# Whole rows of x, all of q inside u, and half a table and a scan on GpSimd, in an eight-core hybrid block

## The chip, the cores and the metric

The kernel runs as one program on the 8 NeuronCores of one Trainium2 chip. The metric is the device time of one execution in microseconds, that of the slowest core. Each core works on 64 of the 512 tokens with all weights, so every core streams the whole set of weights from HBM.

## The reference

```python
h = rms_norm(x, norm1_g)
proj = h @ w_in                       # u, q, k, v, gate_a, gate_b
y_a = s5_mixer(u, ...)                # scan of a complex diagonal system, 64 groups of 64 states
y_b = sink_window_attention(q, k, v, sinks)
merged = gate_a * (y_a @ w_a) + gate_b * (y_b @ w_b)
x = x + merged @ w_o
h2 = rms_norm(x, norm2_g)
x = x + (silu(h2 @ w_gate) * (h2 @ w_up)) @ w_down
return rms_norm(x, normf_g)

# in s5_mixer, z and the output y_a:
_, _, h_re, h_im = lax.associative_scan(combine, (ar, ai, x_re, x_im), axis=1)
y = einsum(c_re, h_re) - einsum(c_im, h_im) + d_skip * ug
z = gelu(y);  return z * sigmoid(z @ w_glu + b_glu)
```

D_MODEL is 2048, D_FF 5632, the sequence 512 tokens, everything in float32. The scan runs over the whole sequence, so a core needs the state at its first token. It computes u for the 448 tokens before its own too, folds them into that state through tables of powers of the system's eigenvalues, and scans only its own 64.

## The kernel before

**u.** The first 90 us compute u = x w_u for 512 tokens in 16 steps over k. Each k has 24 matmuls of 512 columns (line 979): a high part of x times a high part of w, high times low, low times high, into all 8 PSUM banks. ACT makes the high parts (lines 488 and 494 to 496), the squares (499) and the copy `xg` for the later matmuls (501). DVE makes the low parts in place (lines 696 and 702) and adds the squares (707), and between these it doubles the first table of powers (`double`, lines 345 to 348). x and w_u come in eight groups of one to four k. For each group SP issues x in two transfers (lines 402 and 403): 448 tokens before the core's own (1792 B a row and k), and its own 64 (256 B), which land in front.

**The last k.** It runs tile by tile. After four of the eight tiles PE does `stream("q0", 0, 1)`, the first quarter of q, then the sums of squares (lines 1045 to 1049), from which DVE and ACT make the scales `rs`. The other tiles follow.

**Steps.** From there each engine walks the one list `ORDER` and does its own part of every step. "g1:0-1" is the first quarter of a job: two weight units of 1 MB, 16 matmuls of 512 columns (line 1001). "turn g0" evicts and transposes a job's block. The steps of the scan are:
- `power1`: the second half's table of powers, 16 groups, on DVE, 33 instructions (line 784 on).
- `tab0` to `tab7`: transposes of the table on PE (1131), copied to `v_t` by ACT. `past0` to `past7`: matmuls of the past's u with it (1145), reduced by DVE (771 to 776).
- `bu0` to `bu7`: the own tokens' input. POOL builds `u_bd` (458), PE multiplies (1120), ACT evicts into `own` (563).
- `spread0` and `spread1`: POOL copies powers into `a_dup` (435, 438).
- `join`, `scan`, `entry` and `fix`, for each half 0 and 1, all on DVE: fold the past (804 to 806), scan eight steps of eight blocks (`complex_add`, lines 156 to 159), chain the blocks, and add their entries.
- `y0`, `y1`: the outputs (1191), then gelu into `zz`, which the GLU job `l0` reads.
- `scores`, `exps`, `probs`, `values`, `yb`: the attention (1156, 851, 1164, 1172), read by the jobs b0 and b1.

In `ORDER` before, scan0 to fix0 and then scan1 to fix1 stand behind one another between the g and b jobs; "g3:1-2" stands ahead of "scores", and "probs" behind "g3:2-4".

**Weight ring.** Units load into a ring of 16 slots that grows to 19 and more. `load` (lines 361 to 395) waits until the slot's former unit is used (`BEFORE`), and some slots wait for other tiles that lie on them (k_done, past_seen, y_done, zz_ready). From unit 54 (the first of w_a) on, line 388 also waits until the unit three before has landed. SP issues strictly in the order of units. Unit 54's predecessors 50 to 53 are w_l.

Of the kernel before, what the change touches and what calls it, by code (L numbers as in the profile page):

```python
# [176 lines left out]
def build(nc, x_t, weights, lam_p, b_p, c_p, vecs_p, sinks_p, ident_p, bias_p, u_s, out_t):  # L177
    with ExitStack() as ctx:
# [181 lines left out]
        def _(sp):  # L360
# [37 lines left out]
            for g, (k0, n, _, _) in enumerate(GROUPS):  # L398
# [23 lines left out]
        def _(pool):  # L422
            v = nc.gpsimd
            v.memset(ones[:, :], 1.0).then_inc(ones_ready, 1)
# [16 lines left out]

            for step in ORDER:
                if step == "kv":
# [5 lines left out]
                    spread(0)  # L449
                elif step.startswith("bu"):  # L450

                    ct = int(step[-1])
                    if ct == 0:
                        pool.wait_ge(ut_ready, 1)
                        pool.wait_ge(mask_ready, 1)
                    elif ct >= 2:
# [1 line left out]
                    v.tensor_tensor(u_bd[ct % 2][:, :, :], u_turned[:, ct:ct + 1, :].to_broadcast([P, GT, TOK]),
                                    mask[:, :].unsqueeze(2).to_broadcast([P, GT, TOK]), ALU.mult).then_inc(bd_ready, 1)
# [13 lines left out]
        def _(act):  # L473
# [8 lines left out]
            for k in range(KT):  # L482
                g = GROUP_OF[k][0]
                act.wait_ge(x_here[g], 32)
# [823 lines left out]
```

## Time and profile before

| | |
|---|---|
| median of 3 runs | 724.04 us (723.8 to 724.71) |
| profiled execution | 730.18 us |
| its span, slowest core (6) | 728.4 us |
| spans of the cores | 720.7 to 728.4 us |
| granted TensorE clock, means | 0.871 to 0.889 |
| busy: PE, DVE, ACT, POOL | 602.2, 200.9, 107.5, 22.7 us |
| moved by DMA | 236.65 MB, mean 325 GB/s |

The busy shares mix three stages: u (to 100 us), the mixers (to about 320 us) and the feed-forward part with w_o (to the end). Each is to be read by itself, and so are the spells in which the DMA engines move less than elsewhere. One span is one execution on one core; the eight cores' spans differ by 8 us.

### The profile page before, as it was taken

The page shows a single profiled execution, that of the slowest core. Times are in us where ns is not written, and L with a number is a line of the kernel's source. Part 1 is how long each engine was busy: PE and PEld are TensorE (multiplying, and loading weights), DVE is VectorE, ACT ScalarE, POOL GpSimd, SP SyncE. Part 2 cuts the span into 40 slices and gives each one's busy share as a digit, 9 for nine tenths or more (in the row PEclk, how much of TensorE's full clock was granted, in tenths as well). Part 3 has the DMA queues.
Part 4 walks back from the last instruction along what each step waited for, and adds up shares of the span by engine and source line. Part 5 has one row for each costly group of instructions (what it writes and reads, how often), then busy time and mean ns, then how long its engine had stood idle before and what let it go on. Part 6 is the DMA issues. An engine that isn't in the chain of part 4 may idle for free.

```text
span 728.4 us, 7766 instructions; the slowest of 8 cores (720.7 to 728.4 us)
## 1 busy us (share of the span) xinstructions
PE 602.2 (83%) x3173; PEld 281.9 (39%) x3173; DVE 200.9 (28%) x421; ACT 107.5 (15%) x196; POOL 22.7 (3%) x35
## 2 busy tenths in 40 slices
PE   9999999999979288998987787777787777878664
PEld 7888847534434123332242222222222222224332
DVE  4987411599999711000000000000000000000001
ACT  5544441242121000011010000000000000001000
POOL 0000003032010000000000000000000000000000
PEclk9999999999989789887787778979777888788999
DMA  8999999999997999999999999999999999999995
GB/s 226 283 262 338 342 345 319 337 338 343 341 328 260 321 315 322 339 343 338 345 338 337 339 343 342 338 340 338 343 344 328 336 344 340 348 341 327 338 336 170
DMA packets 44754, 236.65 MB, mean 325 GB/s; under 512 B 6416, under 2 KB 15760, under 8 KB 17840
## 3 DMA queue, kind: packets, MB, share of 16 engines
q1 hardware_dynamic: 43648, 233.85, 96.1%
q10 hardware_dynamic: 864, 1.72, 0.7%
q0 software_dynamic: 208, 0.59, 0.4%
q8 instruction: 25, 0.41, 0.2%
q14 instruction: 9, 0.07, 0.0%
HBM read 235.56 MB, written 0.52 MB: 324 GB/s over the span
## 4 chain that ended last, share of the span: by engine, by line
DMA 54%; PE 30%; DVE 13%; issue 1%; ACT 1%; SPq 0%; DVEq 0%
DMA ring<-w_d 19%; DMA ring<-w_U 17%; DMA ring<-w_G 17%; PE acc L1001 14%; PE side L979 6%; DVE tmp L156 3%; PE turn L979 3%; PE acc L979 3%; DVE own L157 2%; DVE own L159 2%; PE side L1145 1%; DVE power L345 1%; DVE b_tmp L346 1%; DMA w_raw<-w_u 1%; PE side L1131 1%
## 5 line engine op out<-in xcount | busy, mean ns | idle before, releaser
L1001 PE MATMUL acc<-ring,xg 128*64 128x512 f32 x1024 | 272.7, 683 | 53.5 <-DMA ring<-w_U 52.2
L1001 PEld LDWEIGHTS acc<-ring,xg 128*64 128x64 f32 x1024 | 84.9, 153 | 219.8 <-issue 218.6
L944 DVE SCALAR_TENSOR_TENSOR s_c<-s_b,turn 128x256 f32<-128x256 f32 x11 | 4.6, 421 | 237.8 <-ACT s_b L637 237.8
L1001 PE MATMUL acc<-ring,m_t 128*64 128x512 f32 x176 | 49.8, 720 | 15.4 <-DMA ring<-w_d 13.9
L1005 PE MATMUL acc<-ring,m_t 128*64 128x256 f32 x352 | 44.5, 399 | 20.0 <-DMA ring<-w_d 19.8
L1005 PEld LDWEIGHTS acc<-ring,m_t 128*64 128x64 f32 x352 | 25.1, 141 | 38.7 <-DMA ring<-w_d 26.3
L1001 PEld LDWEIGHTS acc<-ring,m_t 128*64 128x64 f32 x176 | 15.5, 159 | 48.9 <-issue 47.2
L1001 PE MATMUL acc<-ring,mrg 128*64 128x512 f32 x128 | 33.0, 681 | 1.5 <-DVE mrg L934 1.5
L906 DVE SCALAR_TENSOR_TENSOR g_sb<-acc,resid 128x256 f32<-128x256 f32 (+1 forms) x3 | 1.5, 514 | 116.8 <-PE acc L1001 63.9
L546 ACT ACTIVATE g_sb<-acc,col 128x512 f32<-128x512 f32 x11 | 7.6, 686 | 159.8 <-PE acc L1001 158.1
L696 DVE TENSOR_TENSOR w_low<-w_raw,wk_hi 128x1024 fp32r<-128x1024 f32 x16 | 19.6, 1225 | 17.9 <-ACT wk_hi L496 15.7
L1225 PEld LDWEIGHTS turn<-ident,g_sb 128*128 128x128 f32 x100 | 11.1, 146 | 25.6 <-issue 17.9
L1225 PE MATMUL turn<-ident,g_sb 128*128 128x128 f32 x100 | 17.7, 302 | 3.4 <-ACT g_sb L546 2.9
L979 PE MATMUL side<-w_low,xk_hi 128*128 128x512 f32 x64 | 20.2, 391 | 0.1
L979 PE MATMUL side<-wk_hi,xk_hi 128*128 128x512 f32 x64 | 20.1, 391 | 0.0
L979 PE MATMUL side<-wk_hi,x_low 128*128 128x512 f32 x64 | 20.0, 389 | 0.0
L1001 PEld LDWEIGHTS acc<-ring,mrg 128*64 128x64 f32 x128 | 10.1, 153 | 22.7 <-issue 21.0
L1001 PE MATMUL acc<-ring,ya 128*64 128x512 f32 x64 | 15.9, 654 | 2.2 <-DVE ya L926 2.2
L496 ACT ACTIVATE wk_hi<-w_raw 128x1024 fp32r<-128x1024 f32 x15 | 15.7, 1049 | 5.8 <-DMA w_raw<-w_u 5.8
L488 ACT ACTIVATE xk_hi<-x_raw,vecs 128x512 fp32r<-128x512 f32 x16 | 11.6, 722 | 33.1 <-PE side L979 33.0
L1001 PE MATMUL acc<-ring,yb 128*64 128x512 f32 x64 | 14.4, 597 | 0.7 <-ACT yb L600 0.7
L156 DVE TENSOR_TENSOR tmp<-tmp,a_dup 128x512 f32<-128x512 f32 (+1 forms) x30 | 14.2, 473 | 0.9
(224 smaller groups left out, 545.8 us busy)
## 6 DMA issues: line engine op xcount, KB each, us to landing
ring<-w_G SPq DMA_DIRECT2D x44, 1024.0 KB, 9.2
ring<-w_U SPq DMA_DIRECT2D x44, 1024.0 KB, 9.1
ring<-w_d SPq DMA_DIRECT2D x43, 1024.0 KB, 9.2
ring<-w_g SPq DMA_DIRECT2D x32, 1024.0 KB, 18.8
ring<-w_o SPq DMA_DIRECT2D x16, 1024.0 KB, 9.6
ring<-w_q SPq DMA_DIRECT2D x8, 1024.0 KB, 20.2
ring<-w_b SPq DMA_DIRECT2D x8, 1024.0 KB, 23.4
ring<-w_a SPq DMA_DIRECT2D x8, 1024.0 KB, 9.3
```

The costliest lines, as they stand in the source:

```text
L156: mine(v.tensor_tensor(t, prev.unsqueeze(2).to_broadcast(shape), a.unsqueeze(1).to_broadcast(shape), ALU.mult))
L157: mine(v.tensor_tensor(into, cur, t[:, :, 0], ALU.add))
L159: return v.tensor_tensor(by_part, by_part, t[:, :, 1].rearrange("p n (r g) -> p n r g", r=2)[:, :, ::-1, :], ALU.add)
L345: mine.count(v.tensor_tensor(power[:, gs, :, new], power[:, gs, :, old], a_re, ALU.mult))
L488: run(xk_hi[k % 2][:, :], x_of(x_raw, k), ACT.Copy, scale=vecs[:, k:k + 1]).then_inc(xhi_ready, 1)
L496: run(w_hi, w_of(w_raw, k), ACT.Copy).then_inc(whi_ready, 1)
L546: run(g_sb[nb % 2][:, :], acc[nb % 2][:, :], ACT.Copy, scale=scale).then_inc(g_ready, 1)
L696: v.tensor_tensor(w_of(w_low, k), w_of(w_raw, k), wk_hi[k % 2][:, :].bitcast(F32).rearrange("p (c n) -> p c n", n=P), ALU.subtract).then_i ...
L979: return mm(u_bank[i][:, :], x, w, start=start, stop=stop)
L1001: ins = mm(acc[nb % 2][rows, :], still[job[0]][:, k, :], k_tiles(ring[PLACE[us[e]]], NB)[:, j, :], **flags)
L1005: ins = mm(acc[nb % 2][rows, 0:NB // 2], still[job[0]][:, k, :], w, **flags)
L1225: ins = flip(turned_into[:, i], g_sb[nb % 2][:, P * i:P * i + P], ident[:, :])
```

## The change

It does five things.
1. SP fetches each group of x in one transfer of whole rows, 512 tokens, the core's own last. The high part is laid out with the own tokens first (two ACTIVATEs in place of one), the low part of the first and last 64 tokens goes to a tile of its own (`x_lo0`, two DVE instructions in place of one), and the matmuls take their columns accordingly.
2. The whole of q0 runs inside the last k, ahead of the sums of squares; `kv` comes before `u_turn`.
3. POOL doubles the first 8 of the 16 groups of the second table (step "tab1"), DVE the other 8; PE's tab4 and tab5 wait for POOL's half alone.
4. POOL does scan1, join1 and entry1. The first two u_bd move to its step "kv". The sign of `c_pad` moves from POOL to ACT.
5. `ORDER` is written anew around this.

```diff
-ORDER = ["q0:0-1", "q0:1-4", "u_turn", "kv", "tab0", "g0:0-1", "turn q0", "past0", "tab1", "g0:1-2", "past1", "tab2", "g0:2-3", "past2", "tab3",
-         "g0:3-4", "past3", "b_turn", "power1", "g1:0-1", "turn g0", "bu0", "bu1", "g1:1-2", "bu2", "bu3",
-         "g1:2-3", "bu4", "bu5", "scan0 1-4", "g1:3-4", "bu6", "bu7", "spread1", "scan0 4-8", "join0", "g2:0-1", "turn g1",
-         "tab4", "g2:1-2", "past4", "tab5", "entry0", "g2:2-3", "past5", "tab6", "fix0 0-2", "g2:3-4", "past6", "tab7", "bias",
-         "fix0 2-4", "g3:0-1", "turn g2", "past7", "g3:1-2", "scores", "exps", "fix0 4-8", "g3:2-4", "probs", "scan1 1-4",
-         "skip", "values", "yb", "scan1 4-8", "b0:0-1", "turn g3", "join1", "y0", "entry1", "b0:1-2", "fix1 0-4", "b1:0-1",
-         "turn b0", "fix1 4-8", "b1:1-2", "y1", "l0:0-1", "turn b1", "l0:1-2"]
+ORDER = ["q0:0-4", "kv", "u_turn", "tab0", "g0:0-1", "turn q0", "past0", "tab1", "g0:1-2", "past1", "tab2", "g0:2-3", "past2", "tab3",
+         "g0:3-4", "past3", "b_turn", "power1", "bu0", "bu1", "g1:0-1", "turn g0", "bu2", "bu3", "g1:1-2", "tab4", "scan0 1-4", "bu4", "bu5",
+         "g1:2-3", "past4", "tab5", "scan0 4-8", "bu6", "bu7", "spread1", "g1:3-4", "past5", "tab6", "join0", "entry0", "scan1", "g2:0-1",
+         "turn g1", "past6", "tab7", "bias", "g2:1-2", "past7", "join1", "entry1", "fix0 0-2", "g2:2-3", "scores", "exps", "fix0 2-4", "g2:3-4",
+         "g3:0-1", "turn g2", "fix0 4-8", "probs", "g3:1-2", "skip", "values", "yb", "g3:2-4", "y0", "fix1 0-4", "b0:0-1", "turn g3", "b0:1-2",
+         "b1:0-1", "turn b0", "fix1 4-8", "b1:1-2", "y1", "l0:0-1", "turn b1", "l0:1-2"]
...
-                sp.dma_start(x_raw[g][:, :, TOK:], x_t[:, k0:k0 + n, 0:T - TOK]).then_inc(x_here[g], 16)
-                sp.dma_start(x_raw[g][:, :, 0:TOK], x_t[:, k0:k0 + n, T - TOK:]).then_inc(x_here[g], 16)
+                sp.dma_start(x_raw[g][:, :, :], x_t[:, k0:k0 + n, :]).then_inc(x_here[g], 16)
...
+                elif step == "tab1":
+
+                    pool.wait_ge(tab_done, 4)
+                    pool.wait_ge(dup_ready, 8)
+                    m = HP // 2
+                    mine(v.tensor_copy(power[:, 0:m, :, POS - 2], lam[:, 8:10, HP:HP + m].rearrange("p r g -> p g r")))
+                    for n in (1, 2, 4, 8, 16, 32, 64):
+                        wide = min(m, P // n)
+                        for g0 in range(0, m, wide):
+                            double(v, mine, p_pool, n, g0, g0 + wide)
+                    v.memset(col[:, 2:3], 0.0).then_inc(power_low, 1)
...
+                elif step == "scan1":
+
+                    pool.wait_ge(own_in, 8)
+                    pool.wait_ge(dup_ready, 16)
+                    by_four = p_pool[:, :].rearrange("p (n q w) -> p n q w", q=2, w=2 * HP)
+                    for s in range(1, L):
+                        for m in (0, MO // 2):
+                            ms = slice(m, m + MO // 2)
+                            mine(complex_add(v, mine, own[1][:, s, ms], own[1][:, s - 1, ms], a_dup[:, 1, 0], MO // 2, by_four))
+                elif step == "join1":
+
+                    pool.wait_ge(past_ready, 8)
+                    join(v, mine, 1, p_pool)
+                elif step == "entry1":
+
+                    enter(v, mine, 1, p_pool, entry1_ready)
...
-                run(xk_hi[k % 2][:, :], x_of(x_raw, k), ACT.Copy, scale=vecs[:, k:k + 1]).then_inc(xhi_ready, 1)
+                run(xk_hi[k % 2][:, TOK:], x_of(x_raw, k)[:, 0:T - TOK], ACT.Copy, scale=vecs[:, k:k + 1])
+                run(xk_hi[k % 2][:, 0:TOK], x_of(x_raw, k)[:, T - TOK:], ACT.Copy, scale=vecs[:, k:k + 1]).then_inc(xhi_ready, 1)
...
-                    mine(v.tensor_copy(power[:, :, :, POS - 2], lam[:, 8:10, HP:].rearrange("p r g -> p g r")))
+                    mine(v.tensor_copy(power[:, HP // 2:, :, POS - 2], lam[:, 8:10, HP + HP // 2:].rearrange("p r g -> p g r")))
                     for n in (1, 2, 4, 8, 16, 32):
-                        double(v, mine, b_tmp, n, 0, HP)
-                    for g0 in (0, HP // 2):
-                        double(v, mine, b_tmp, 64, g0, g0 + HP // 2)
+                        double(v, mine, tmp, n, HP // 2, HP)
+                    for g0 in (HP // 2, HP * 3 // 4):
+                        double(v, mine, tmp, 64, g0, g0 + HP // 4)
...
-                            stream("q0", 0, 1)
+                            stream("q0", 0, KT // UK)
...
-                    pe.wait_ge(power_ready, 1 + ct // 4)
+                    pe.wait_ge(*((power_ready, 1) if ct < 4 else (power_low, 1) if ct < 6 else (power_ready, 2)))
```

With the new order the planner gives slots in another order too: the first b1 unit takes the new slot 18 (which waits for past7), and the four w_l units take the slots of g3:0, g3:1 (twice) and g3:2.

## Rows read from the trace of the kernel before

**Rows 1.** The page, parts 2 and 4: GB/s in 40 slices; the chain.

```profile
GB/s 226 283 262 338 342 345 319 337 338 343 341 328 260 321 315 322 339 343 338 345 338 337 339 343 342 338 340 338 343 344 328 336 344 340 348 341 327 338 336 170
...
DMA 54%; PE 30%; DVE 13%; issue 1%; ACT 1%; SPq 0%; DVEq 0%
```

**Rows 2.** Waits of SP's queue, 190 to 235 us: total, times, longest.

```profile
SPq L388 <- DMA ring<-w_l: 27.4, 3, 21.7
```

**Rows 3.** DMA packets of 20 to 60 us, then of 60 to 90 us.

```profile
DMA packets 8183, 11.22 MB, mean 281 GB/s; under 512 B 1682, under 2 KB 6845, under 8 KB 7869
...
DMA packets 1399, 10.22 MB, mean 341 GB/s; under 512 B 153, under 2 KB 153, under 8 KB 153
```

**Rows 4.** Windows: busy us of PE, PEld, DVE, ACT, POOL, clock, DMA share, GB/s.

```profile
20.00:40.00 20.00, 20.00 (x90) 16.58 (x89) 19.52 (x41) 9.27 (x15) 0.00 (x0) 1.00 0.98 289
40.00:60.00 20.00, 20.00 (x90) 16.58 (x89) 17.46 (x29) 9.94 (x16) 0.00 (x0) 1.00 0.95 272
```

**Rows 5.** Groups by form, 10 to 90 us: busy, mean ns, idle before.

```profile
L696 DVE TENSOR_TENSOR w_low<-w_raw,wk_hi 128x1024 fp32r<-128x1024 f32 x15 | 18.4, 1225 | 15.9 <-ACT wk_hi L496 15.7
...
L488 ACT ACTIVATE xk_hi<-x_raw,vecs 128x512 fp32r<-128x512 f32 x15 | 10.8, 722 | 33.0 <-PE side L979 33.0
```

**Rows 6.** SP's timeline, the tile w_l, and the issues of out_t.

```profile
199.24 5.80 SPq L390 DMA_DIRECT2D ring<-w_l  x4
226.84 21.79 SPq L390 DMA_DIRECT2D ring<-w_a  x8
...
DMA to landing us min/median/max: 24.2/27.9/30.6
...
out_t<-xo SPq DMA_DIRECT2D x2, 256.0 KB, 2.2
```

**Rows 7.** PE's timeline: start, length, line, instruction, idle before.

```profile
201.03 7.09 PE L1001 MATMUL acc<-ring,xg 128*64 128x512 f32 x32
213.29 1.97 PE L1164 MATMUL side<-ident,prob 128*128 128x128 f32 x8 [5.17 <-DVE prob L851]
```

**Rows 8.** DVE's timeline, the first instructions of the steps that count.

```profile
143.11 0.69 DVE L771 TENSOR_TENSOR prods<-side,bb 128x512 f32<-128x512 f32 x1 [2.93 <-PE side L1145]
...
145.64 0.18 DVE L784 COPY power<-lam 128x32 f32<-128x32 f32 x1
...
165.03 0.69 DVE L156 TENSOR_TENSOR tmp<-own,a_dup 128x512 f32<-128x512 f32 x1
...
176.94 0.27 DVE L804 TENSOR_TENSOR tmp<-past,a_dup 128x64 f32<-128x64 f32 x1
...
181.86 0.22 DVE L156 TENSOR_TENSOR tmp<-tmp,a_dup 128x64 f32<-128x64 f32 x1
...
186.84 0.69 DVE L771 TENSOR_TENSOR prods<-side,bb 128x512 f32<-128x512 f32 x1
...
201.21 1.29 DVE L839 TENSOR_TENSOR score<-side,bias 128x512 f32<-128x512 f32 x2 [0.16 <-PE side L1156]
...
204.27 0.68 DVE L156 TENSOR_TENSOR tmp<-tmp,a_dup 128x512 f32<-128x512 f32 x1
...
211.57 0.17 DVE L849 TENSOR_TENSOR den<-den,sink_e 128x8 f32<-128x8 f32 x1
```

**Rows 9.** POOL's and DVE's timelines: u_bd alone, and beside the power table.

```profile
126.21 1.17 POOL L458 TENSOR_TENSOR u_bd<-u_turned,mask 128x256 f32<-128x256 f32 x2
...
156.67 1.40 POOL L458 TENSOR_TENSOR u_bd<-u_turned,mask 128x256 f32<-128x256 f32 x1 [0.15 <-PE side L1120]
...
152.36 1.22 DVE L345 TENSOR_TENSOR power<-power 128x1024 f32<-128x1024 f32 x1
...
156.08 1.52 DVE L345 TENSOR_TENSOR power<-power 128x1024 f32<-128x1024 f32 x1
157.52 1.63 DVE L346 TENSOR_TENSOR b_tmp<-power 128x1024 f32<-128x1024 f32 x1
```

**Rows 10.** One window, columns as in rows 4.

```profile
213.00:219.00 6.00, 5.01 (x20) 2.79 (x21) 5.69 (x12) 1.90 (x4) 0.00 (x0) 0.63 1.00 341
```

More of the change, by code:

```diff
@@ L200, in build @@
         wk_hi = [at(f"wk_hi{i}", [P, HALF], kb, F32R) for i, kb in enumerate((176.5, 170.5))]
+        x_lo0 = [at(f"x_lo0_{i}", [P, P], 206.5 + i / 2, F32R) for i in range(2)]
         bs_t = at("bs_t", [P, GP, GC], 180.5)
@@ L449, in _ @@
                     spread(0)
+                    pool.wait_ge(ut_ready, 1)
+                    pool.wait_ge(mask_ready, 1)
+                    for ct in range(2):
+                        own_rows(ct)
+                elif step == "tab1":
[8 more added lines that the diff above has]
+                    v.memset(col[:, 2:3], 0.0).then_inc(power_low, 1)
@@ L450, in _ @@
                 elif step.startswith("bu"):
                     ct = int(step[-1])
[L453 to L456, printed above, removed]
+                    if ct >= 2:
                         pool.wait_ge(bu_done, ct - 1)
[L458 to L459 removed]
+                        own_rows(ct)
@@ L597, in _ @@
                             ).then_inc(pt_ready, 1)
+                elif step == "skip":
+                    act.wait_ge(c_here, 16)
+                    run(c_pad[:, 1], c_pad[:, 1], ACT.Copy, scale=-1.0).then_inc(c_ready, 1)
                 elif step == "yb":
@@ new lines, in _ @@
+                elif step == "join0":
+                    dve.wait_ge(past_ready, 4)
+                    dve.wait_ge(dup_ready, 8)
+                    join(v, mine, 0, tmp)
+                elif kind == "scan0":
+                    dve.wait_ge(own_in, 4)
+                    dve.wait_ge(dup_ready, 8)
+                    for s in range(*map(int, rest.split("-"))):
+                        mine(complex_add(v, mine, own[0][:, s], own[0][:, s - 1], a_dup[:, 0, 0], MO, scratch(MO)))
+                elif step == "entry0":
+                    enter(v, mine, 0, tmp, entry_ready)
+                    dve.wait_ge(entry_ready, 1)
@@ L976, in u_part @@
                 j, n = TILES[i]
-                x = (xk_hi[k % 2][:, :] if hi_x else x_of(x_low, k))[:, P * j:P * j + P]
+                if hi_x:
+                    x = xk_hi[k % 2][:, P * j:P * j + P]
+                else:
+                    x = x_of(x_low, k)[:, P * j - TOK:P * j + TOK] if j else x_lo0[k % 2][:, :]
                 w = wk_hi[k % 2][:, NB * n:NB * n + NB] if hi_w else w_of(w_low, k)[:, 4 * n:4 * n + 4, :]
@@ L1047, in _ @@
                                 mm(out_[rows, P + 5:P + 6], own_sq, ones[:, 0:1], start=True, stop=True)
-                            for j in range(QT):
-                                ins = mm(out_[:, P + j:P + j + 1], sq_all[:, P * j:P * j + P], ones[:, 0:1],
+                            for e, part in enumerate((own_sq, sq_all[:, 0:TOK])):
+                                mm(out_[64 * e:64 * e + 64, P:P + 1], part, ones[:, 0:1], start=True, stop=True)
+                            for j in range(1, QT):
+                                ins = mm(out_[:, P + j:P + j + 1], sq_all[:, P * j - TOK:P * j + TOK], ones[:, 0:1],
                                          start=True, stop=True)
```

83 lines of the change are left out of this document (40 added, 43 removed).

## The prediction

> **What bounds the kernel now.** I read the page first: the bytes moved per slice and the chain that ended last [rows 1]. The reader is to see that nearly every slice moves 320 to 348 GB/s, and that from about 320 us to the end the chain is weight transfers. 236.65 MB at some 342 GB/s is 692 us of a 728.4 us span. So the time is the transfers plus what they lose. The slices with the largest loss are the first three, the one at 218 to 236 us and the last. Next the waits of SP's own queue: it stood 21.7 us at one weight load, behind the landing of a w_l unit [rows 2]. From the first w_a unit on, line 388 lets only three units be under way; before that SP runs as far ahead as ring slots come free. A microsecond on PE, DVE, ACT or POOL therefore counts only if it frees a slot too late for the queue, and a microsecond of transfer counts in full, until the queue runs dry.
>
> **x as whole rows.** Removed: 8 transfers, 2048 pieces of 256 B and their 128 completions; 1792 B pieces become 2048 B. Two stretches give a price per packet. 20 to 60 us: 8183 packets, 11.22 MB [rows 3], at busy shares of 0.98 and 0.95 [rows 4], that is 16 engines x 38.6 us = 618 engine-us. 60 to 90 us: 1399 packets, 10.22 MB [rows 3], full, 480 engine-us. Two equations in ns per packet and us per MB give 13.6 ns and 45.1 us. 2176 packets x 13.6 ns / 16 = 1.85 us. If the k-tiles of a group also fuse to one piece, 3200 packets give 2.7 us. Bounds: nothing, and all that the two stretches lack, (342 - 289)/342 x 20 + (342 - 272)/342 x 20 = 7.2 us. I take **-2.0 us**.
>
> The price on the engines: per k one more ACTIVATE and one more DVE instruction. ACT stood 33.0 us waiting for PE ahead of line 488, DVE 15.9 us ahead of line 696 [rows 5]. 16 more instructions of 0.2 us (a 128x64 on DVE [rows 8]) to 0.4 us (half an xk_hi [rows 5]) are 3 to 6 us on each, inside that; nothing on PE. If that cover failed, PE would slip by some 3 us in u, and the weight queue would not notice, as it then holds many units.
>
> **All of q ahead of the sums; u_turn behind kv.** PE does the same matmuls in another order. rs comes some 11 us later, so ACT's evictions do too; kv's 7.5 us now stand in front of the u_turn that needs them. Slots of q come free sooner. Nothing, or a few tenths off PE alone.
>
> **The moved matrix work on DVE.** The place that decides is the new order "turn g2, fix0 4-8, probs, g3:1-2": PE reads g3's second quarter only after probs, and probs stands in DVE's queue behind all of fix0. Before, g3 was read at 201 us, ahead of probs [rows 7]. How long is DVE's queue? Up to past3 at 143.1 nothing moves on PE. Then, from the starts of consecutive steps [rows 8]: past3 2.5; power1, of 19.4 us before, for half the groups (half of 1024 columns saves 0.53, 1.22 [rows 9] against 0.69, and I take half of that for 512 columns and so on; 6.3 in all) 13.1; scan0, seven steps in 11.9; past4 to 7, 4 x 2.5 = 10.1; join0 2.4 (what remains of 4.9 after a past); entry0 5.0; fix0, eight steps, 13.6; scores 3.1. Sum 61.7, so fix0 ends at 204.8, probs' numbers are there 1.7 later (211.6 to PE's 213.3), PE's transposes take 1.8 and g3:1 3.6: **211.9 us**. scan1, join1 and entry1 are off DVE, but stand behind this point, so they don't bring it forward.
>
> **The same work on POOL.** Added there: 44 instructions for the table, 42 for scan1, 30 for join1 and entry1, all with two SBUF operands, beside a DVE that does the same. The trace has that pairing only in u_bd. Alone, a 128x256 takes 0.59 us (1.17 for two); beside DVE's power table one takes 1.40, and DVE's 1.22 us instruction took 1.52 and 1.63 [rows 9]. So each one costs DVE 0.3 to 0.4 us, take 0.35, about as much time as it takes work away. Until fix0 ends: some 26 of that size (6 of the table, 6 u_bd, 14 of scan1; the rest of the table runs before DVE's) x 0.35 = 9.1; 28 of half the size x 0.18 (estimate, by columns) = 5.0; 30 small x 0.1 (estimate) = 3.0; 17.1 us. DVE's past and scores steps (13.2 of 61.7) read PSUM or one operand, and I count them free: x 0.79 = **13.4 us**. Bounds: 0, if POOL slips between DVE's instructions, and 17 or more. POOL's own length (some 54 us alone, up to twice that in company) ends near 205 to 220 us, about when fix1 can start.
>
> The Trainium skill, page "SBUF — State Buffer", section "Who interferes with whom", says that a VectorE instruction with two SBUF inputs and a GpSimd instruction that reads SBUF hold one port in turn, and that the loser fully blocks. That speaks against the change. The rows show a part of the block only (0.35 of 0.59 us); what the whole would give is the last rival.
>
> **New waits.** POOL has u_bd 2 to 7 queued behind its table half, and PE's bu2 and tab4 wait for that. The table starts after tab1 on PE, near 128 us; seven blocks of two 256 and two 128 columns at 0.59 and 0.39 (the latter an estimate between the rows of 0.59 and POOL's short ones) are 13.7, sixteen short ones 5: it ends near 148, and bu2 is wanted near 151. Twice as slow in company it would end at 165; most of it has no DVE beside it, since DVE waits for PE there, so I take 148 to 154 and at most 3 us of PE time, which the DVE queue hides. DVE waits for entry1 ahead of fix1, behind which stand probs' successors only: the b-job's read of turn and y1. The sign of c_pad on ACT, some 1 us, stands between two evictions and holds nobody. The first b1 unit now waits until past7 has been read, near 190 to 200 us; the queue then still holds work to 208 us.
>
> **Where it meets the queue.** By the new order of units, the second w_l unit takes a slot that g3:1 frees. The first w_l unit was issued at 199.2 and landed 24.2 later, at 223.4; the second let SP go on at 226.8 [rows 6]. With x 2.0 faster the queue would be empty at 221.4 in place of 223.4. A load takes 1.4 us to its first bytes (256 KB in 2.2 us [rows 6], less 0.8 of transfer), so the unit must be issued by 220.0. At 211.9 there are 8 us to spare. With 13.4 us of contention, probs comes at 219.9. PE has then idled over 8 us; before, after 5.2 us idle, it ran at a granted 0.63 over 213 to 219 us [rows 7, 10], nearer 1.2 than 2.4 GHz, and I add 1.3 us: g3:1 ends 219.9 + 1.8 + 3.6 + 1.3 = 226.6. The unit lands at 226.6 + 1.4 + 3.1 = 231.1, against 226.8: +4.3. The fourth needs g3:2, at 226.6 + 3.8 (skip, values, yb) + 3.6 = 234.0, while the queue wants it at 232.8: +1.2. The 2.0 us of x are eaten, since the queue waits for PE whatever it gained. **+5.5 us.** The path to zz doesn't decide: y1 comes late as well, but the slots it frees are asked for at 260 us and later.
>
> **Rivals.** (a) Forecast: contention empties the ring, 729.5. (b) The other side: POOL fits between. It decides at 8 us of delay on DVE, 60% of my count. For it: the 0.35 is from six instructions, the small ones may cost nothing. Then the queue never runs dry and x is paid out: 722.0. (c) Both about cancel, delay near 9 us: 724. (d) The full lock: DVE stands still for POOL's whole instructions, (26 x 0.59 + 28 x 0.39 + 30 x 0.25) x 0.79 = 26.5 us, which makes the unit 13 us later again: some 742. The durations of the smaller ones are estimates between POOL's 0.59 and its short ones.
> The lock as the Trainium skill's page "SBUF — State Buffer" has it is (d); the rows so far bear it out in kind and not in size.
>
> **Numbers.** The profiled execution took 730.18 us (span 728.4); the median of the runs is 724.04, 6 less. The sums shift both alike: 724.04 + 5.5 = **729.5**. Chances: (a) 0.50, (b) 0.32, (c) 0.13, (d) 0.05. A measurement of this kernel can tell about 0.2% (1.4 us) from no change. Faster 0.32, same 0.13, slower 0.55. Signs are mixed, so the likeliest case's own range is 726 to 735; the whole range goes from (b) with 3 us of x, 721.0, to (a) with all 17 us and a slow clock, 737.0.
>
> **What would show it.** Right: DVE's 512-column instructions in scan0 and fix0 above 0.69 us, PE idle 8 us or so ahead of the probs transposes, probs at 218 to 222 us, a slice of DMA near 215 to 232 us well below 300 GB/s, and SP waiting for PE at the w_l loads. x right: slices two and three at 300 GB/s or more with fewer packets under 512 B. Wrong: probs before 214 us and no dip; or PE waiting for the table at tab4 or bu2, which would empty the ring near 170 us already; or a first 60 us that gains more than 3 us.

## The result, and the profile after

| | before | after |
|---|---|---|
| median | 724.0 us (723.8 to 724.71, 4 runs) | 736.18 us (734.76 to 738.12, 4 runs) |
| ratio, 95% interval | | 1.0168 (1.0143 to 1.0193) |
| profiled execution | 730.18 us, span 728.4 | 736.63 us, span 734.8 |
| busy DVE, POOL | 200.9, 22.7 us | 189.2, 73.3 us |

The kernel is 12.2 us slower. The forecast was 5.5 us slower, 729.5; the time lies inside its whole range (721 to 737), at the upper end, and just outside the range of its likeliest case (726 to 735).

The page of after, parts 2 to 4: GB/s in 40 slices, packets, the chain. They answer to [rows 1].

```profile
GB/s 231 304 311 333 345 291 343 339 291 279 247 258 326 332 336 322 343 341 329 339 337 339 338 341 339 343 342 341 342 339 339 346 334 344 334 347 341 341 342 173
DMA packets 41555, 236.65 MB, mean 322 GB/s; under 512 B 4240, under 2 KB 11536, under 8 KB 14512
...
DMA 57%; PE 30%; DVE 10%; issue 1%; ACT 1%; SPq 1%; DVEq 0%
```

A slice is 18.4 us. Slices two and three rose from 283 and 262 to 304 and 311, which is x. Slices nine to twelve, 147 to 220 us, fell from 338, 343, 341, 328 to 291, 279, 247, 258. There the 12 us went, and more.

The same in windows, core 7 of after: us, busy us (instructions) of PE, PEld, DVE, ACT, POOL, then clock, DMA share, GB/s. The first two answer to [rows 4].

```profile
20.00:40.00 20.00, 20.00 (x89) 16.52 (x88) 19.52 (x45) 10.51 (x20) 0.00 (x0) 1.00 1.00 305
40.00:60.00 20.00, 20.00 (x90) 16.56 (x89) 18.17 (x34) 10.29 (x19) 0.00 (x0) 1.00 0.99 322
...
160.00:180.00 20.00, 18.34 (x165) 9.18 (x162) 19.17 (x32) 7.31 (x14) 15.75 (x25) 1.00 0.71 260
180.00:200.00 20.00, 9.02 (x93) 5.06 (x92) 18.00 (x39) 1.09 (x2) 15.61 (x28) 0.70 0.74 247
200.00:220.00 20.00, 13.14 (x82) 5.34 (x78) 17.76 (x34) 4.46 (x19) 11.83 (x30) 0.84 0.82 263
220.00:240.00 20.00, 19.65 (x134) 8.88 (x136) 7.05 (x14) 3.45 (x5) 0.00 (x0) 0.86 0.92 326
```

PE is busy 9.0 and 13.1 us of two windows, DVE 18.0 and 17.8: TensorE stands and waits for VectorE, the DMA share is 0.71 to 0.82, and for long stretches no unit is asked for. SP's own waits say the same, here for 185 to 204 us and then for 212 to 228 us (total, times, longest). Before, over 190 to 235 us, its longest wait was for a landing [rows 2]; now these are waits for PE to use a unit up. (A total can be longer than its window, as a wait that reaches into it counts whole.)

```profile
SPq L414 <- PE acc L1049: 24.3, 2, 17.1
...
SPq L414 <- PE acc L1049: 16.6, 2, 14.1
```

PE's timeline of after. The weight lines are the four quarters of g1 (the first, third and fourth are shown), g2:0, g2:1, then g2:2 behind past7, and g3:1 behind probs. The last two lines answer to [rows 7].

```profile
148.42 3.65 PE L1049 MATMUL acc<-ring,xg 128*64 128x512 f32 x16
...
160.95 3.65 PE L1049 MATMUL acc<-ring,xg 128*64 128x512 f32 x16
...
168.36 3.65 PE L1049 MATMUL acc<-ring,xg 128*64 128x512 f32 x16
...
173.90 3.65 PE L1049 MATMUL acc<-ring,xg 128*64 128x512 f32 x16
...
181.91 3.65 PE L1049 MATMUL acc<-ring,xg 128*64 128x512 f32 x16
...
196.54 1.98 PE L1195 MATMUL side<-u_past,v_t 128*64 128x64 f32 x32 [10.98 <-DVE prods L836]
198.27 5.30 PE L1049 MATMUL acc<-ring,xg 128*64 128x512 f32 x16
...
220.35 1.97 PE L1214 MATMUL side<-ident,prob 128*128 128x128 f32 x8 [6.88 <-DVE prob L896]
222.25 5.27 PE L1049 MATMUL acc<-ring,xg 128*64 128x512 f32 x16
```

The same weight lines in the kernel before, which the forecast did not lay beside the new order: g1:0, g1:3, g2:1, g2:2.

```profile
145.01 3.65 PE L1001 MATMUL acc<-ring,xg 128*64 128x512 f32 x16
...
161.97 3.65 PE L1001 MATMUL acc<-ring,xg 128*64 128x512 f32 x16
...
172.47 3.65 PE L1001 MATMUL acc<-ring,xg 128*64 128x512 f32 x16
...
178.01 3.65 PE L1001 MATMUL acc<-ring,xg 128*64 128x512 f32 x16
```

Every quarter is later: g1:0 by 3.4 us, g1:3 by 6.4, g2:1 by 9.4, g2:2 by 20.3, the last because PE stood 11 us at past7. g2:2 then took 5.3 us instead of 3.65, at a granted clock of 0.68 (198.27 to 203.5 us) after the idle spell. What past7 waited for stands in VectorE's queue: join0 and entry0, whose first instructions are these, and behind them past6's products, from 195.0 us on.

```profile
180.83 0.52 DVE L366 TENSOR_TENSOR tmp<-past,a_dup 128x64 f32<-128x64 f32 x1
...
185.86 0.36 DVE L155 TENSOR_TENSOR tmp<-tmp,a_dup 128x64 f32<-128x64 f32 x1
```

### The profile page after: what moved, and what is told of

The parts are those of the page before. It is cut to its first block, busy times and chain, and to the rows that moved or that the text cites. A ratio compares the mean times of both kernels' runs of the same rounds, so it can differ in the third digit from the quotient of the medians.

```text
span 734.8 us, 7861 instructions; the slowest of 8 cores (730.2 to 734.8 us)
## 1 busy us (share of the span) xinstructions
PE 574.4 (78%) x3175; PEld 278.7 (38%) x3175; DVE 189.2 (26%) x386; ACT 111.5 (15%) x213; POOL 73.3 (10%) x152
## 2 busy tenths in 40 slices
DMA packets 41555, 236.65 MB, mean 322 GB/s; under 512 B 4240, under 2 KB 11536, under 8 KB 14512
## 4 chain that ended last, share of the span: by engine, by line
DMA 57%; PE 30%; DVE 10%; issue 1%; ACT 1%; SPq 1%; DVEq 0%
DMA ring<-w_U 19%; DMA ring<-w_d 19%; DMA ring<-w_G 17%; PE acc L1049 13%; PE side L1027 5%; PE turn L1027 3%; PE acc L1027 3%; DVE tmp L155 2%; DMA w_raw<-w_u 2%; DVE own L156 1%; DVE own L158 1%; PE side L1195 1%; PE side L1241 1%; PE turn L1275 1%; DVE power L346 1%
## 5 line engine op out<-in xcount | busy, mean ns | idle before, releaser
L1049 PE MATMUL acc<-ring,xg 128*64 128x512 f32 x1024 | 253.9, 642 | 77.0 <-DMA ring<-w_U 75.5
L1049 PEld LDWEIGHTS acc<-ring,xg 128*64 128x64 f32 x1024 | 82.1, 146 | 230.3 <-issue 229.0
L1049 PE MATMUL acc<-ring,m_t 128*64 128x512 f32 x176 | 47.0, 682 | 20.5 <-DMA ring<-w_d 19.0
L1049 PE MATMUL acc<-ring,mrg 128*64 128x512 f32 x128 | 27.9, 594 | 1.5 <-DVE mrg L979 1.5
L1195 PE MATMUL side<-u_past,v_t 128*64 128x64 f32 x256 | 9.8, 234 | 12.6 <-DVE prods L836 12.6
L1275 PE MATMUL turn<-ident,g_sb 128*128 128x128 f32 x100 | 16.6, 287 | 3.7 <-ACT g_sb L601 3.2
L542 ACT ACTIVATE xk_hi<-x_raw,vecs 128x448 fp32r<-128x448 f32 x16 | 10.7, 668 | 34.3 <-PE side L1027 33.0
L1195 PEld LDWEIGHTS side<-u_past,v_t 128*64 128x64 f32 x256 | 9.4, 149 | 16.7 <-issue 16.7
## 6 DMA issues: line engine op xcount, KB each, us to landing
ring<-w_b SPq DMA_DIRECT2D x8, 1024.0 KB, 11.7
```

The costliest lines, as they stand in the source:

```text
L542: run(xk_hi[k % 2][:, TOK:], x_of(x_raw, k)[:, 0:T - TOK], ACT.Copy, scale=vecs[:, k:k + 1])
L1049: ins = mm(acc[nb % 2][rows, :], still[job[0]][:, k, :], k_tiles(ring[PLACE[us[e]]], NB)[:, j, :], **flags)
L1195: ins = mm(out_[64 * h:64 * h + 64, n0:n0 + QT * GC], v_t[:, g, r, 64 * h:64 * h + 64], u_past[ct // 4][:, :, c0:c0 + GC], start=True, sto ...
L1275: ins = flip(turned_into[:, i], g_sb[nb % 2][:, P * i:P * i + P], ident[:, :])
```

## The experiments

**Theory.** Two points hold back the ring, both at the end of VectorE's queue: past7 (which finds join0 and entry0 ahead of it) and probs (which finds fix0 ahead of it). VectorE is late at both because GpSimd works beside it. Units that one late point holds back can't be made up before the next, so the later point covers the earlier one. **Rivals:** the order of the steps alone starves the ring; the two engines' contention costs time in any order; probs alone is to blame, as forecast; each dry stretch counts for itself.

These runs were on two other chips of the kind, where the kernel before took 733.7 to 734.6 us; the kernel after was repeated on the first of the two and took 743.22. The kernels "entry0 later", "probs last", "order of before, again" and "the same, x in two" ran on the second. So ratios to the kernel before on the same chip are compared; times 724 they are on the scale of the first table. Most intervals are 0.3 to 0.45% to either side, so two kernels have to differ by some 4 us to be told apart by their times; smaller differences below rest on the windows. "Lost" is (340 - GB/s) / 340 x 20 us, added over the four windows from 160 to 240 us, each the mean of the 8 cores of one execution.

| kernel | ratio (95%) | GB/s 0-60 | 160-180 | 180-200 | 200-220 | 220-240 | lost, us |
|---|---|---|---|---|---|---|---|
| before (first chip) | 1 | 273 | 330 | 337 | 329 | 324 | 2.3 |
| after (first chip) | 1.0168 (1.0143 to 1.0193) | 289 | 261 | 252 | 287 | 298 | 15.5 |
| after, again | 1.0157 (1.0118 to 1.0195) | 281 | 268 | 257 | 275 | 300 | 15.2 |
| x in two transfers | 1.0136 (1.0088 to 1.0184) | 268 | 289 | 254 | 277 | 307 | 13.7 |
| g2 forward | 1.0174 (1.0112 to 1.0237) | 281 | 275 | 323 | 314 | 201 | 14.5 |
| g1 forward | 1.0125 (1.0080 to 1.0170) | 280 | 269 | 259 | 305 | 302 | 13.2 |
| entry0 later | 1.0139 (1.0092 to 1.0187) | 281 | 270 | 322 | 332 | 204 | 13.7 |
| probs last | 1.0106 (1.0061 to 1.0151) | 281 | 257 | 261 | 275 | 337 | 13.5 |
| both moves | 1.0020 (0.9991 to 1.0049) | 279 | 276 | 322 | 336 | 332 | 5.6 |
| no second scan | 1.0028 (0.9986 to 1.0071) | 280 | 252 | 313 | 337 | 335 | 7.2 |
| order of before | 0.9975 (0.9940 to 1.0010) | 281 | 317 | 338 | 334 | 322 | 2.9 |
| order of before, again | 0.9982 (0.9952 to 1.0011) | 281 | 313 | 339 | 333 | 314 | 3.6 |
| the same, x in two | 1.0014 (0.9983 to 1.0045) | 268 | 320 | 338 | 333 | 318 | 3.0 |
| before, x alone | 0.9987 (0.9958 to 1.0016) | 280 | 336 | 334 | 335 | 320 | 2.0 |

**After, again.** No edit.

> The kernel after, unchanged, on the chip of this group of runs, as the measure for the others of the group. Both theories: 1.014 to 1.019 of the kernel before. If a kernel that runs on another chip than the first comparison has another ratio, the others of the group are read against this one.

1.0157: the same ratio on the second chip. The others are read against this one.

**The order of before, with all three parts of the change.**

```diff
-         "g0:3-4", "past3", "b_turn", "power1", "bu0", "bu1", "g1:0-1", "turn g0", "bu2", "bu3", "g1:1-2", "tab4", "scan0 1-4", "bu4", "bu5",
...
+         "g0:3-4", "past3", "b_turn", "power1", "g1:0-1", "turn g0", "bu0", "bu1", "g1:1-2", "bu2", "bu3",
+         "g1:2-3", "bu4", "bu5", "scan0 1-4", "g1:3-4", "bu6", "bu7", "spread1", "scan1", "scan0 4-8", "join0", "g2:0-1", "turn g1",
+         "tab4", "g2:1-2", "past4", "tab5", "entry0", "g2:2-3", "past5", "tab6", "fix0 0-2", "g2:3-4", "past6", "tab7", "bias",
+         "fix0 2-4", "g3:0-1", "turn g2", "past7", "g3:1-2", "scores", "exps", "fix0 4-8", "g3:2-4", "probs",
...
```

> All three parts of the change as after (x whole, all of q ahead of the sums, GpSimd's half table and second scan), but the steps between b_turn and y1 in the order of before, with the second scan's steps in the places they had. GpSimd's share of the work and its overlap with VectorE stay. Theory (the dry ring comes from quarters of g1 and g2 put behind tab, past and bu): each quarter of g1 and g2 is reached within a few us of before, no stretch between 150 and 205 us falls under 300 GB/s for long, only x's gain is left: 720 to 723 us. Rival (the contention of GpSimd and VectorE starves the ring in any order): 728 us or more.

0.9975, that is 722.2 on the first chip's scale, 13 us less than after with the same work on the same engines. Windows of it, core 2:

```profile
160.00:180.00 20.00, 20.00 (x143) 9.20 (x144) 19.01 (x32) 7.09 (x14) 16.60 (x28) 1.00 1.00 328
180.00:200.00 20.00, 16.14 (x138) 8.80 (x136) 18.97 (x38) 3.21 (x6) 14.84 (x25) 0.83 1.00 332
200.00:220.00 20.00, 15.48 (x114) 7.58 (x110) 15.41 (x30) 4.56 (x20) 11.73 (x30) 0.91 0.99 335
```

POOL is as busy beside DVE as in after (16.6, 14.8, 11.7 us against 15.8, 15.6, 11.8), and the DMA share is 0.99 to 1.00. VectorE is slowed by it too: the instruction of entry0 that takes 192 ns without GpSimd's scan, and 577 in after, took 581 here (core 7).

```profile
L157 DVE TENSOR_TENSOR tmp<-own,tmp 128x32 f32<-128x32 f32 x7 | 4.1, 581 | 0.2
```

PE still waits for VectorE here and there, but with quarters ahead of the waits, so nobody lacks a slot. The rival that contention costs time in any order falls.

**The second scan left out**, in the order of after. On GpSimd the arithmetic of scan1, join1 and entry1 is not done.

```diff
-                    by_four = p_pool[:, :].rearrange("p (n q w) -> p n q w", q=2, w=2 * HP)
-                    for s in range(1, L):
...
-                    join(v, mine, 1, p_pool)
...
-                    enter(v, mine, 1, p_pool, entry1_ready)
+                    v.memset(entry1[:, :, :], 0.0).then_inc(entry1_ready, 1)
```

> The kernel after, with the arithmetic of the second scan, of its join and of its entry left out on GpSimd (entry1 is filled with zeros; the second half of the scan's values is therefore not computed); order of the steps, waits and the half power table as after. Theory (GpSimd slows VectorE, and the late entry0 and probs starve the ring): with GpSimd idle from 170 us on, join0 and entry0 take their 2.4 and 5.0 us of before instead of 5.0 and 9.2, past7 and probs come 8 to 12 us sooner, the ring's dry stretch at 195 to 215 us shrinks to a few us, and the time is 723 to 727 us. Rival (the order of the steps alone starves the ring): 733 us or more.

1.0028, 726.0 on the first scale, 9.3 us less than after. So the order alone does not make the loss either. In the median of the cores past7 came 8.8 us sooner than in after, again (186.9 against 195.7), and probs 9.9 us (209.7 against 219.6), both as expected. Two windows of core 2, PE's line at past7, and two of VectorE's groups (busy, mean ns):

```profile
160.00:180.00 20.00, 20.00 (x174) 10.19 (x172) 19.07 (x36) 7.83 (x15) 6.44 (x10) 1.00 0.75 261
180.00:200.00 20.00, 16.80 (x154) 8.45 (x152) 17.26 (x50) 1.68 (x3) 0.31 (x1) 0.91 0.99 311
```

```profile
190.91 1.15 PE L1189 MATMUL side<-u_past,v_t 128*64 128x64 f32 x32 [3.20 <-DVE prods L830]
```

```profile
L155 DVE TENSOR_TENSOR tmp<-tmp,a_dup 128x64 f32<-128x64 f32 x7 | 1.6, 225 | 0.2
L156 DVE TENSOR_TENSOR tmp<-own,tmp 128x32 f32<-128x32 f32 x7 | 1.3, 192 | 0.2
```

PE waits 3.2 us at past7 in place of 11.0, VectorE's small instructions are back at 225 and 192 ns, and the loss is nearly gone from 180 us on (2.0 of the 7.2 us). What stays is 160 to 180 us, 252 GB/s: that dip comes from the order. Against the kernel before, the order costs 2 us by itself, with 3 to either side, and the contention nothing that can be told; together they cost 11 to 12 us.

**One late point at a time.** First g2's quarters each one place forward, so that PE uses units up while it would wait:

```diff
-         "turn g1", "past6", "tab7", "bias", "g2:1-2", "past7", "join1", "entry1", "fix0 0-2", "g2:2-3", "scores", "exps", "fix0 2-4", "g2:3-4",
+         "turn g1", "g2:1-2", "past6", "tab7", "bias", "g2:2-3", "past7", "join1", "entry1", "fix0 0-2", "g2:3-4", "scores", "exps", "fix0 2-4",
```

> The kernel after with each quarter of g2 from the second on one place further ahead: g2:1 before past6, g2:2 before past7, g2:3 before scores. TensorE then uses units up while VectorE is still in join0 and entry0, in place of waiting 11 us at past7 with nothing taken. probs and g3:1 stay where they are. Theory of the last dip: g2:2 begins 10 us sooner, the fall to 252 GB/s at 180 to 200 us shrinks, but the two w_l units are still freed at 222 to 227 us: within 1.5 us of the kernel after. Theory of the sum: (340 - 252) x 20 / 340 = 5.2 us of it come back, 4 to 5 us less than the kernel after.

1.0174, no gain. Core 2:

```profile
180.00:200.00 20.00, 10.68 (x102) 5.75 (x100) 18.00 (x39) 1.09 (x2) 15.94 (x29) 0.79 0.99 329
200.00:220.00 20.00, 10.52 (x66) 4.48 (x62) 17.79 (x35) 4.46 (x19) 11.79 (x30) 0.76 0.92 302
220.00:240.00 20.00, 19.30 (x132) 8.81 (x134) 7.41 (x14) 3.44 (x5) 0.00 (x0) 0.85 0.64 204
```

The dip at 180 to 200 us is filled (252 to 323 GB/s over the cores) and opens again at 220 to 240 us (298 to 201), of the same size: the w_l units still wait for g3:1 behind probs. Each dry stretch counting for itself would have given 4 to 5 us less than after, 1.009 to 1.010, which lies below the interval (1.0112 to 1.0237), so that theory falls.

Then join0 and entry0 behind past7:

```diff
-         "g1:2-3", "past4", "tab5", "scan0 4-8", "bu6", "bu7", "spread1", "g1:3-4", "past5", "tab6", "join0", "entry0", "scan1", "g2:0-1",
-         "turn g1", "past6", "tab7", "bias", "g2:1-2", "past7", "join1", "entry1", "fix0 0-2", "g2:2-3", "scores", "exps", "fix0 2-4", "g2:3-4",
+         "g1:2-3", "past4", "tab5", "scan0 4-8", "bu6", "bu7", "spread1", "g1:3-4", "past5", "tab6", "scan1", "g2:0-1",
+         "turn g1", "past6", "tab7", "bias", "g2:1-2", "past7", "join0", "entry0", "join1", "entry1", "fix0 0-2", "g2:2-3", "scores", "exps", "fix0 2-4", "g2:3-4",
```

> The kernel after with join0 and entry0 behind past7; probs stays ahead of g3:1. Of the two late points only the one at past7 is gone; VectorE's queue to the end of fix0 is as long as in after, so probs comes at 219 to 223 us. Theory: the fall at 180 to 200 us goes and one at 200 to 240 us takes its place; within 2 us of the kernel after, ratio 1.013 to 1.019. Rival (past7 alone makes the loss): ratio 1.000 to 1.006.

1.0139. The same picture from VectorE's side: 322 and 332 GB/s up to 220 us, then 204. past7 alone is not to blame.

Then probs behind g3:2-4:

```diff
-         "g3:0-1", "turn g2", "fix0 4-8", "probs", "g3:1-2", "skip", "values", "yb", "g3:2-4", "y0",
+         "g3:0-1", "turn g2", "g3:1-2", "fix0 4-8", "g3:2-4", "probs", "skip", "values", "yb", "y0",
```

> The kernel after with g3:1-2 ahead of fix0 4-8 and probs behind g3:2-4, as in the kernel before; join0 and entry0 stay where after has them, so TensorE still waits some 11 us at past7. Of the two late points only the one at probs is gone. Theory (two points at which units are held, one behind the other, and the later covers the earlier): g3:1 no longer ends at 227 us but near 217, yet the units that past7 held back at 196 us are late all the same; 0 to 5 us less than the kernel after, ratio 1.009 to 1.017. Rival (probs alone makes the loss, as the forecast had it): as the kernel with both moves, ratio 1.000 to 1.005.

1.0106. The last dip is gone (337), those of past7 stay (261, 275). 7.7 us of the loss remain without probs in the way, with 3.3 to either side, so probs alone, the forecast's mechanism, is not to blame either. The size is rough: two of the four executions took 740 us and two 747.

Both moves together:

> The kernel after with join0 and entry0 of VectorE behind past7 (so that past6 and past7 find VectorE free) and with g3:1-2 ahead of fix0 4-8, probs behind g3:2-4: TensorE waits for VectorE neither ahead of g2:2 nor ahead of g3:1. GpSimd's work and the order up to spread1 stay as after, so the fall at 160 to 180 us stays. Theory of the last dip: what counted is gone, the time is 7 to 12 us less than the kernel after, 724 to 729 us on the first chip's scale (ratio 1.000 to 1.007). Theory of the sum: only the 160 to 180 us dip is left, 4.6 us, less 2.8 us of x: ratio 1.002 to 1.006. Rival (GpSimd and VectorE's contention acts on the transfers themselves): no change to the kernel after.

1.0020, 9.9 us less than after. Alone the moves give 1.3 and 3.7 us, together 9.9. The intervals are too wide to show by the times alone that this is more than the sum. The windows say it more clearly: each move alone leaves 13.6 and 13.5 of 15.2 us lost, both leave 5.6. Core 2:

```profile
160.00:180.00 20.00, 18.32 (x169) 9.17 (x164) 19.18 (x32) 7.33 (x14) 15.82 (x25) 1.00 0.82 272
180.00:200.00 20.00, 18.73 (x165) 8.63 (x160) 16.02 (x36) 1.09 (x2) 17.34 (x35) 1.00 0.99 329
200.00:220.00 20.00, 8.66 (x34) 3.17 (x36) 17.73 (x37) 4.46 (x19) 8.92 (x24) 0.66 1.00 334
```

POOL works as much as ever, and from 200 to 220 us PE is busy 8.7 us only; the DMA share is 1.00 all the same. PE's idle time costs nothing where it stands ahead of a quarter that nobody waits for. The 160 to 180 us dip is left, as without the second scan, and both kernels end 0.4 to 0.5% above the order of before, some 3 us. That is the best estimate of the order's own price; the intervals overlap.

**g1's quarters forward**, bu, tab4, past4 and past5 behind them:

```diff
-         "g0:3-4", "past3", "b_turn", "power1", "bu0", "bu1", "g1:0-1", "turn g0", "bu2", "bu3", "g1:1-2", "tab4", "scan0 1-4", "bu4", "bu5",
-         "g1:2-3", "past4", "tab5", "scan0 4-8", "bu6", "bu7", "spread1", "g1:3-4", "past5", "tab6", "join0", "entry0", "scan1", "g2:0-1",
+         "g0:3-4", "past3", "b_turn", "power1", "g1:0-1", "turn g0", "bu0", "bu1", "g1:1-2", "bu2", "bu3",
+         "g1:2-3", "bu4", "bu5", "scan0 1-4", "g1:3-4", "bu6", "bu7", "spread1", "tab4", "scan0 4-8", "past4", "tab5", "past5", "tab6", "join0", "entry0", "scan1", "g2:0-1",
```

> The kernel after with the four quarters of g1 in the places of before, ahead of bu, tab4, past4 and past5, which follow them; from join0 on as after. Theory of the last dip (only the latest late point counts: units held back at 160 to 180 us would be held back again by probs and g3:1 at 220 us): the fall to 260 GB/s between 160 and 180 us shrinks, the one at 200 to 220 us deepens by as much, and the time stays within 1.5 us of the kernel after. Theory of the sum (each dry stretch counts for itself): about 5 us less than the kernel after, which is what 160 to 180 us lose against 340 GB/s: (340 - 261) x 20 / 340 = 4.6 us.

1.0125 (1.0080 to 1.0170), 2.3 us less than after. The interval covers both forecasts, within 1.5 us of after and 5 us less, so this time tells neither from the other. And the dip at 160 to 180 us did not shrink (269), against both expectations. PE's timeline shows why: g1:3 came at 163.24 us, and then g2:0 only at 177.56, as tab4 to past5 now stand between. These two lines are of core 6.

```profile
163.24 3.65 PE L1049 MATMUL acc<-ring,xg 128*64 128x512 f32 x16
...
177.56 3.65 PE L1049 MATMUL acc<-ring,xg 128*64 128x512 f32 x16
```

A step that is moved past the quarters comes back in front of the next ones. The order of before spreads tab and past over g2 and g3.

**What x gives.** x alone in the kernel before (its part of the diff: one `dma_start` a group, `x_lo0`, and the column slices), and x in two transfers again in the kernel after:

```diff
-                sp.dma_start(x_raw[g][:, :, :], x_t[:, k0:k0 + n, :]).then_inc(x_here[g], 16)
+                sp.dma_start(x_raw[g][:, :, 0:T - TOK], x_t[:, k0:k0 + n, 0:T - TOK]).then_inc(x_here[g], 16)
+                sp.dma_start(x_raw[g][:, :, T - TOK:], x_t[:, k0:k0 + n, T - TOK:]).then_inc(x_here[g], 16)
...
-                act.wait_ge(x_here[g], 16)
+                act.wait_ge(x_here[g], 32)
```

> The kernel before with only the first part of the change: x in whole rows, one transfer a group, and the column slices that follow from it. Order of the steps and all of GpSimd's work are as before. Theory: the first 60 us move about 16 GB/s more on every core of the kernel after, which is 16 x 60 / 342 = 2.8 us of transfers at the full rate of 342 GB/s, and with the order of before the ring of weight units has no dry stretch behind it that could eat them: 721.5 us, between 721.0 and 722.5. Rival: the loss in the kernel after comes from x too, because the units land earlier than their quarters are wanted and the ring stands full; then this kernel gains under 1 us, 723.2 or more.

> The kernel after with the tokens of x again in two transfers a group, 448 and then 64 of them; all else as after. Theory: in the kernel after the weight units wait for TensorE to use them up between 150 and 205 us, so that time won ahead of it is lost there again, and time lost ahead of it costs nothing: 736 us as after, within 1.5. Rival: the first 60 us count in full, and the 2 to 3 us that whole rows give come back as 738.5 to 739.5 us.

x alone: 0.9987 (0.9958 to 1.0016), 1 us less with 2 us to either side. This run tells neither of its theories from the other. x split in the kernel after: 1.0136 against 1.0157. The first 60 us fell from 281 to 268 GB/s, (281 - 268) x 60 / 340 = 2.3 us, and the time did not rise; 160 to 180 us rose from 268 to 289. The rival, 738.5 us or more (1.020), lies above the interval (1.0088 to 1.0184). So time lost ahead of a dry ring was free here, and time won ahead of it is lost in it.

The same edit in the order of before:

> All of the change but whole rows of x, in the order of before: the tokens of x in two transfers a group, GpSimd's half table and second scan, all of q ahead of the sums. It stands to the kernel in the order of before with all three parts as the kernel with x in two transfers stood to the kernel after. Theory: with no dry ring behind it x counts in full, and GpSimd's work next to VectorE's costs nothing where no unit waits for it: ratio 1.000, between 0.998 and 1.002. Rival (GpSimd's work costs transfer time by itself): 1.004 or more.

1.0014, against 0.9975 and 0.9982 with whole rows: 2.6 us, near the 2.3 us from the windows, though the intervals overlap. GpSimd's work and q's new place, in the order of before and without x, are worth nothing that can be told.

> All three parts of the change in the order of before, a second time, to narrow its interval. Its first group gave a ratio of 0.9975 to the kernel before. Theory: x's 2 to 3 us are left and nothing is lost: 0.996 to 0.998. Rival: no gain that can be told, 0.999 or more.

0.9982. Twice below 1 by some 1.5 us, and neither interval leaves 1 out. It is the fastest of all kernels here, 722 to 723 us on the first scale, and 13 us ahead of after; against the kernel before it is a gain that these runs don't prove.

## Why the prediction was right and wrong

**x: right in size.** Forecast -2.0 us, bounds 0 to 7.2. The packets fell from 44,754 to 41,555, by the 3200 of the variant in which the k-tiles of a group fuse, for which the text gave 2.7. The windows give 2.3 us; the pair of runs in the order of before gives 2.6 and the kernel before with x alone 1.0, neither clear of the noise. That the queue would eat it was forecast too, and shown by splitting x again.

**All of q ahead: right.** No cost in the order of before. Core 7 of after reached tab0 1.7 us later than core 6 of before (121.79 against 120.10), but that is a spell of low clock on this core, told below. On the cores without it, five in after and six in before, tab0 came at 119.5 to 120.3 us and at 120.1 to 121.2.

**DVE's queue and the contention: the sum right, partly by luck.** The forecast had fix0's end at 204.8 + 13.4 = 218.2 and probs at 219.9; measured were 218.6 and 220.35. g3:1 was to end at 226.6 and ended at 227.5, with 5.27 us against a forecast 3.6 + 1.3. But the parts were otherwise than thought. Of the 13.8 us by which fix0 ended after 204.8, 1.7 are the later start of this core and 2.2 are waits for PE at past7 and scores. Contention gave about 10: 3.1 in scan0, 2.6 in join0, 4.2 in entry0 and 0.3 in power1. In fix0, for which the forecast had counted it too, there was none: 13.2 us against 13.6, though POOL worked on to 215 us. VectorE in after, 160 to 219 us, busy and mean ns by form:

```profile
L156 DVE TENSOR_TENSOR own<-own,tmp 128x256 f32<-128x256 f32 x15 | 8.5, 564 | 0.5
...
L155 DVE TENSOR_TENSOR tmp<-tmp,a_dup 128x512 f32<-128x512 f32 x8 | 5.5, 690 | 0.2
L838 DVE TENSOR_REDUCE past<-prods 128x32 f32<-128x1024 f32 x4 | 4.9, 1220 | 0.1
L156 DVE TENSOR_TENSOR tmp<-own,tmp 128x32 f32<-128x32 f32 x7 | 4.0, 577 | 0.2
L155 DVE TENSOR_TENSOR tmp<-tmp,a_dup 128x64 f32<-128x64 f32 x7 | 3.1, 439 | 0.2
L833 DVE TENSOR_TENSOR prods<-side,bb 128x512 f32<-128x512 f32 x4 | 2.8, 691 | 1.0 <-PE side L1195 0.9
...
L366 DVE TENSOR_TENSOR tmp<-past,a_dup 128x64 f32<-128x64 f32 x3 | 2.1, 692 | 0.1
...
L158 DVE TENSOR_TENSOR tmp<-tmp 128x32 f32<-128x32 f32 x7 | 1.3, 191 | 0.2
```

The small instructions of entry0 and join0 suffered most: 577 ns in place of 192, 439 in place of 225, 692 in place of 267. entry0 took 9.2 us in place of 5.0 and join0 5.0 in place of 2.4, together 6.8 of the 13.8 us, and these two stand in front of past6 and past7. Spread evenly over VectorE's queue, as the forecast had it, join0 and entry0 with 7.4 of its 48.5 moved us would bear 13.4 x 7.4 / 48.5 = 2.0.

**The failed step** is the last sentence of "New waits": "The first b1 unit now waits until past7 has been read, near 190 to 200 us; the queue then still holds work to 208 us." past7 was read from 198.6 to 199.9, inside the forecast, and that wait cost nothing. But SP issued no unit between 186.0 and 203.6: the next b0 units needed slots that g2:2 frees, and g2:2, behind past7 on PE, ended at 203.57. SP's issues of w_b before and after that gap, and the window from 195 to 200 us, with 31 GB/s on this core:

```profile
L414 SPq DMA_DIRECT2D ring<-w_b x2: 328/423/518, 185.6 to 186.0; - x2
...
L414 SPq DMA_DIRECT2D ring<-w_b x3: 328/360/431, 203.6 to 204.5; - x3
...
195.00:200.00 5.00, 3.46 (x37) 2.33 (x39) 3.99 (x9) 0.00 (x0) 2.41 (x5) 0.50 0.11 31
```

The queue was empty near 195, and had run dry in part from 160 to 175 us (206 to 254 GB/s in steps of 5 us). The forecast shows no row for its 208 us. In the kernel before, the two w_b units issued at 187.2 and 187.6 us landed 23.7 and 26.6 us later, at 211 and 214, so the figure is of that kernel's size, whose quarters of g1 and g2 stood ahead of tab and past. The forecast never dated these quarters by the new order (3.4, 6.4, 9.4 and 20.3 us later). It asked what is late for w_l only. "PE waits at most 3 us" looked at POOL's table, which ended at 149.5 us, as forecast, and cost PE nothing; the 11 us came from VectorE, in whose queue past6 and past7 stand behind join0 and entry0.

**The price of the meeting point, +5.5 us, measured +12.2.** The forecast's chain from probs to w_l holds: it set the end in the kernels with g2 forward and with entry0 later. Its price did not hold, because it was reckoned from a queue that would be full until then. Of the signs named beforehand, probs at 220.35 us, PE idle 6.9 us ahead of it and SP waiting 14.1 us at a w_l load came. "A slice near 215 to 232 us well below 300" did not: these 17 us moved 305 GB/s in the mean of the cores (329 before), and the deepest slices lay earlier, at 165 to 220 us. The 512-column instructions rose above 0.69 us in scan0 (0.795) but not in fix0 (0.690). An empty ring near 170 us had been named as a sign of a late table; it came, and from late quarters.

**Rivals.** (b), no contention and 722.0: the kernel without the second scan stands for it, though POOL still makes its half table there, and is at 726.0. The queue still ran dry at 160 to 180 us, so even a GpSimd that takes nothing from VectorE would not have paid x out in this order. (d), the full lock, would have brought probs 26.5 us later; it came 13.8 later. The Trainium skill's page "SBUF — State Buffer", section "Who interferes with whom", says that on trn2 a reduction never contends, and that a DVE instruction with at most one SBUF input, outside the perf modes that use two ports, does not contend with GpSimd. The trace agrees: TENSOR_REDUCE kept its 1220 ns, and the products that read PSUM 691. Of the forms with two SBUF inputs two did not slow here, `tmp<-tmp` at 191 and `tmp<-tmp,a_dup` of 512 columns at 690 ns; the cause was not tried.

## What to carry to other kernels

When a weight ring is fed in a fixed order, date every step that frees a slot by the new order, not the last one alone: a matmul step that waits on VectorE's queue should have a weight quarter ahead of it. Where several late points follow one another, mending one can move the dip to the next and leave the time nearly as it was (0 to 4 us here, against 10 for both), so mend them together before judging a mending. And moving work to GpSimd can be free, as it was in the order of before, or cost 1.3%, according to whether what VectorE is late for frees a slot.

## What had not been expected of the hardware

GpSimd beside VectorE stretched short instructions the most: a 128x32 of 192 ns took 577, a 128x512 of 702 took 795. GpSimd's own instructions were longer there as well, a 128x256 took 623 ns in the table and 805 in the scan, though on other tiles:

```profile
L155 POOL TENSOR_TENSOR p_pool<-own,a_dup 128x256 f32<-128x256 f32 x14 | 11.3, 805 | 3.9 <-ACT own L618 2.9
...
L346 POOL TENSOR_TENSOR power<-power 128x256 f32<-128x256 f32 x7 | 4.4, 623 | 0.5
```

TensorE's clock also fell without an idle spell before it. On core 7 of after it was granted 0.61 between 109 and 113.4 us, right behind the sums of squares and with PE busy throughout, and the last tiles' matmuls came 0.43 us apart in place of 0.23. That is near 1.2 of its two levels, 1.2 and 2.4 GHz. The columns are those of the windows above.

```profile
107.00:109.00 2.00, 2.00 (x23) 1.83 (x22) 0.00 (x0) 0.00 (x0) 0.00 (x0) 1.00 1.04 311
109.00:113.40 4.40, 4.40 (x14) 3.46 (x14) 2.23 (x5) 2.62 (x5) 0.00 (x0) 0.61 0.95 324
```

It cost PE 1.6 us (8 matmuls x 0.2), about what core 7 was late by at tab0. The change did not bring it: cores 0, 3 and 7 had the spell in after, and cores 2 and 3 in before, where it stood at 0.50 over 100 to 102 us, again behind the sums of squares. Every kernel here had such a spell between 92 and 118 us on two or more of its cores. So a difference of 1 to 2 us between one core of before and one of after can be this and nothing else: look at the other cores before putting it down to the change. No run here tells what brings it on, or why on some cores only.
